# Mixing stage: gates of branch b as a phase of their own, output projection in two parts

### Which function is being tuned?

```python
for l in range(DEPTH):
    ...
    o_a = swa_attention(...)                       # 512 wide
    o_b = gla_attention(...)                       # 4 heads of 256
    o_b = rmsnorm(o_b, gla_out_norm[l]...)
    o_b = o_b * jax.nn.silu(r_b)
    y_a = o_a @ w_proj_a[l]
    y_b = o_b @ w_proj_b[l]
    merged = jax.nn.sigmoid(gate_a) * y_a + jax.nn.sigmoid(gate_b) * y_b
    x = x + merged @ w_out[l]
    ...
```

### Which lines change?

The pairs `gb` become two phases of eight slabs each: `gb` (all gate tiles of branch b) and `pb` (all its projections). The eight sigmoids are kept in `gate_b`, which lies where `gl_v` lay. A gate tile's bank is now freed by ScalarE. In the programs of ScalarE and VectorE the fill `a5` goes ahead of the first half of `ob`, and the second half of `ob` goes behind the second gate of `gb`. The merge adds (`conv`) directly behind its product, ahead of the split. The output projection runs the first seven blocks of its tiles 0 and 1, then the eighth block of both, then tiles 2 to 7 as before.

```diff
@@ plan
-        add(f"b{n}_gb", f"b_gb_{n}", 0, 2 * KD, D)
+        add(f"b{n}_gb", f"b_gb_{n}", 0, KD, D)
+        add(f"b{n}_pb", f"b_pb_{n}", 0, KD, D)
@@ tile_plan: who frees the banks
-        elif phase.endswith("_ga") or phase.endswith("_gb"):
+        elif phase.endswith("_ga"):
             add(phase, "v" * 2 * KD)
-        elif phase.endswith("_r"):
+        elif phase.endswith("_pb"):
+            add(phase, "v" * KD)
+        elif phase.endswith("_r") or phase.endswith("_gb"):
             add(phase, "a" * KD)
@@ build
+        gate_b = gl_v[:].rearrange("p t (f u) -> p (t f) u", u=T)
@@ mix_pe
             for j in range(KD):
-                bank_free(pe, o0 + 2 * j)
-                multiply(pe, s0 + 2 * j, o0 + 2 * j, h_hi, h_lo)
-                bank_free(pe, o0 + 2 * j + 1)
+                bank_free(pe, o0 + j)
+                multiply(pe, s0 + j, o0 + j, h_hi, h_lo)
+            s0, o0 = start[f"b{n}_pb"], first_tile[f"b{n}_pb"]
+            for j in range(KD):
+                bank_free(pe, o0 + j)
                 if j == 0:
                     pe.wait_ge(mix_ready, 2 * KD * n + KD)
-                multiply(pe, s0 + 2 * j + 1, o0 + 2 * j + 1, ob_hi, ob_lo)
+                multiply(pe, s0 + j, o0 + j, ob_hi, ob_lo)
+
+        def mix_out_pe(pe, n):
+
+            s0, o0 = start[f"b{n}_out"], first_tile[f"b{n}_out"]
+            for first, end in ((0, KD - 1), (KD - 1, KD)):
+                for j in range(2):
+                    if first == 0:
+                        bank_free(pe, o0 + j)
+                        pe.wait_ge(lo_ready, s0 + j + 1)
+                    for b in range(first, end):
+                        w = slice(b * P, (b + 1) * P)
+                        pe.wait_ge(mix_ready, 2 * KD * n + KD + b + 1)
+                        mm = three(pe, psum[(o0 + j) % 4][:, 0:T], w_hi[(s0 + j) % RING][:, w], w_lo[(s0 + j) % RING][:, w],
+                                   mg_hi[:, b, :], mg_lo[:, b, :], b == 0, b == KD - 1)
+                    if end == KD:
+                        mm.then_inc(slab_used, 1)
+            for j in range(2, KD):
+                bank_free(pe, o0 + j)
+                multiply(pe, s0 + j, o0 + j, mg_hi, mg_lo)
@@ mix_act
+            fill_act(act, n, "a", 5)
             ob_act(act, n, 0)
             root_act(act, n, 1)
-            fill_act(act, n, "a", 5)
             fill_act(act, n, "a", 6)
-            ob_act(act, n, 1)
             fill_act(act, n, "a", 7)
             s0, o0 = start[f"b{n}_gb"], first_tile[f"b{n}_gb"]
             for j in range(KD):
-                act.wait_ge(slab_used, s0 + 2 * j + 1)
-                act.wait_ge(*freed_by(o0 + 2 * j - 3))
-                act.activation(gate[j % 2][:], psum[(o0 + 2 * j) % 4][:, 0:T], ACT.Sigmoid).then_inc(mix_sig, 1)
-                split_hi(act, s0 + 2 * j + AHEAD)
-                split_hi(act, s0 + 2 * j + 1 + AHEAD)
+                if j == 0:
+                    act.wait_ge(gl_pv, GLA_HEADS * (n + 1))
+                if j == 2:
+                    ob_act(act, n, 1)
+                act.wait_ge(slab_used, s0 + j + 1)
+                act.activation(gate_b[:, j, :], psum[(o0 + j) % 4][:, 0:T], ACT.Sigmoid).then_inc(freed_a, 1)
+                split_hi(act, s0 + j + AHEAD)
+            s0 = start[f"b{n}_pb"]
+            for j in range(KD):
+                split_hi(act, s0 + j + AHEAD)
                 act.wait_ge(mix_sum, KD * n + j + 1)
                 act.activation(mg_hi[:, j, :], conv[j % 2][:], ACT.Copy).then_inc(mix_hi, 1)
@@ mix_dve
+            fill_dve(dve, n, "a", 5)
             ob_dve(dve, n, 0)
-            fill_dve(dve, n, "a", 5)
+            fill_dve(dve, n, "a", 6)
             inv_dve(dve, n, 1)
-            fill_dve(dve, n, "a", 6)
-            ob_dve(dve, n, 1)
             fill_dve(dve, n, "a", 7)
             s0, o0 = start[f"b{n}_gb"], first_tile[f"b{n}_gb"]
             for j in range(KD):
-                k = s0 + 2 * j
-                split_lo(dve, k + AHEAD)
-                dve.wait_ge(mix_sig, 2 * KD * n + KD + j + 1)
-                dve.wait_ge(slab_used, k + 2)
-                dve.tensor_tensor(prod[j % 2][:], psum[(o0 + 2 * j + 1) % 4][:, 0:T], gate[j % 2][:], ALU.mult)\
-                    .then_inc(freed_v, 2)
-                split_lo(dve, k + 1 + AHEAD)
-                dve.wait_ge(*freed_by(o0 + 2 * j + 1))
-                dve.tensor_tensor(conv[j % 2][:], half_a[:, j, :], prod[j % 2][:], ALU.add).then_inc(mix_sum, 1)
+                if j == 2:
+                    ob_dve(dve, n, 1)
+                split_lo(dve, s0 + j + AHEAD)
+            s1, o1 = start[f"b{n}_pb"], first_tile[f"b{n}_pb"]
+            for j in range(KD):
+                dve.wait_ge(*freed_by(o0 + j))
+                dve.wait_ge(slab_used, s1 + j + 1)
+                dve.tensor_tensor(prod[j % 2][:], psum[(o1 + j) % 4][:, 0:T], gate_b[:, j, :], ALU.mult).then_inc(freed_v, 1)
+                dve.wait_ge(*freed_by(o1 + j))
+                dve.tensor_tensor(conv[j % 2][:], half_a[:, j, :], prod[j % 2][:], ALU.add).then_inc(mix_sum, 1)
+                split_lo(dve, s1 + j + AHEAD)
                 dve.wait_ge(mix_hi, 2 * KD * n + KD + j + 1)
                 dve.tensor_tensor(mg_lo[:, j, :], conv[j % 2][:], mg_hi[:, j, :], ALU.subtract).then_inc(mix_ready, 1)
@@ TensorE's program
                 mix_pe(pe, n)
-                pe.wait_ge(mix_ready, 2 * KD * (n + 1))
-                linear_pe(pe, f"b{n}_out", mg_hi, mg_lo)
+                mix_out_pe(pe, n)
```

More of the change, by code:

```diff
@@ L198, in arrays @@
         out[f"b_ga_{n}"] = pairs(tiles(ga), short)
-        out[f"b_gb_{n}"] = pairs(tiles(gb), tiles(a["w_proj_b_2"][n]))
+        out[f"b_gb_{n}"] = tiles(gb)
+        out[f"b_pb_{n}"] = tiles(a["w_proj_b_2"][n])
         out[f"b_out_{n}"] = tiles(a["w_out_2"][n])
@@ L1854, in fill_dve @@
                 split_lo(dve, k + AHEAD)
-                dve.wait_ge(mix_sig, 2 * KD * n + j + 1)
+                dve.wait_ge(mix_sig, KD * n + j + 1)
                 dve.wait_ge(slab_used, k + 2)
```

### What does the profiler show before the change?

One profiled execution on the slowest core, in us unless ns is written; L12 is line 12 of the kernel. 1 busy time (PEld: TensorE's weight loads), 2 busy tenths in 40 slices (PEclk: granted clock), 3 DMA queues, 4 the chain that ended last, 5 costly groups with the idle time before them and its releaser, 6 DMA issues.

```text
span 2694.3 us, 48971 instructions
## 1 busy us (share of the span) xinstructions
PE 2484.7 (92%) x19596; PEld 2339.4 (87%) x19596; DVE 1757.8 (65%) x2528; ACT 1423.8 (53%) x2261; POOL 269.3 (10%) x192
## 2 busy tenths in 40 slices
PE   5798998999999978679999989999999998998999
PEld 2674677999999977679999978989999998898999
DVE  6876755766766667867666554676666655566765
ACT  6465654765754744347555435455545543444553
POOL 2340000000001045620000000000000010000000
PEclk8998988999999998889999978999999998899999
DMA  7664412556555522125555622445565562245554
GB/s 293 229 240 171 141 63 95 187 183 209 199 189 175 170 95 91 66 78 190 202 202 193 208 99 71 172 157 172 193 205 195 191 214 79 87 157 172 174 200 141
DMA packets 114365, 441.09 MB, mean 164 GB/s; under 512 B 6832, under 2 KB 7856, under 8 KB 113712
## 3 DMA queue, kind: packets, MB, share of 16 engines
q1 hardware_dynamic: 114224, 439.15, 47.4%
HBM read 438.07 MB, written 1.05 MB: 163 GB/s over the span
## 4 chain that ended last, share of the span: by engine, by line
PE 81%; DVE 9%; ACT 5%; issue 3%; DMA 2%; POOL 1%; SPq 0%; ACTq 0%; DVEq 0%; POOLq 0%
PE bank L472 23%; PE bank L474 22%; PE bank L473 22%; PE bank L1223 3%; DVE w_lo L463 2%; PE bank L1238 2%; DMA raw<-in_ada 2%; ACT w_hi L454 1%; PE bank L1225 1%; PE bank L1246 1%; PE bank L1500 1%; DVE hx_rp L1599 1%; PE bank L568 1%; PE bank L1915 1%; PE bank L569 1%
## 5 line engine op out<-in xcount | busy, mean ns | idle before, releaser
L463 DVE TENSOR_TENSOR w_lo<-raw,w_hi 128x1024 fp32r<-128x1024 f32 (+2 forms) x730 | 886.8, 1221 | 515.5 <-ACT w_hi L454 514.0
L472 PE MATMUL bank<-h_hi,w_hi 128*128 128x256 f32 x3808 | 1090.7, 286 | 43.4 <-DVE h_lo L729 14.9
L473 PE MATMUL bank<-h_lo,w_hi 128*128 128x256 f32 x3808 | 1070.2, 281 | 0.0
L474 PE MATMUL bank<-h_hi,w_lo 128*128 128x256 f32 x3808 | 1069.6, 281 | 0.0
L454 ACT ACTIVATE w_hi<-raw 128x1024 fp32r<-128x1024 f32 (+2 forms) x730 | 746.0, 1029 | 398.9 <-PE bank L474 393.3
L472 PEld LDWEIGHTS bank<-h_hi,w_hi 128*128 128x128 f32 x3808 | 732.8, 192 | 56.1 <-issue 29.3
L473 PEld LDWEIGHTS bank<-h_lo,w_hi 128*128 128x128 f32 x3808 | 734.2, 193 | 1.3 <-issue 0.7
L474 PEld LDWEIGHTS bank<-h_hi,w_lo 128*128 128x128 f32 x3808 | 733.2, 193 | 0.0
L472 PE MATMUL bank<-act_hi,w_hi 128*128 128x256 f32 x1232 | 340.4, 276 | 0.0
L474 PE MATMUL bank<-act_hi,w_lo 128*128 128x256 f32 x1232 | 340.1, 276 | 0.0
L473 PE MATMUL bank<-act_lo,w_hi 128*128 128x256 f32 x1232 | 340.0, 276 | 0.0
(11 more groups left out here) (290 smaller groups left out, 3287.9 us busy)
## 6 DMA issues: line engine op xcount, KB each, us to landing
raw<-in_b_up SPq DMA_DIRECT2D x88, 1024.0 KB, 4.9
raw<-in_up SPq DMA_DIRECT2D x66, 1024.0 KB, 4.9
raw<-in_ada SPq DMA_DIRECT2D x48, 1024.0 KB, 5.0
raw<-in_b_down SPq DMA_DIRECT2D x48, 1024.0 KB, 4.9
raw<-in_down SPq DMA_DIRECT2D x36, 1024.0 KB, 4.9
raw<-in_hg_x SPq DMA_DIRECT2D x16, 1024.0 KB, 4.9
raw<-in_b_gla SPq DMA_DIRECT2D x16, 1024.0 KB, 4.9
raw<-in_b_ga SPq DMA_DIRECT2D x16, 1024.0 KB, 4.9
```

Source lines behind the costliest of these rows:

```text
L463: dve.tensor_tensor(w_lo[k % RING][:, 0:width], raw[p % RAW][:, place, 0:width], w_hi[k % RING][:, 0:width], ALU.subtract).then_inc(lo_rea ...
L472: pe.matmul(out_ap, a_hi, b_hi, start=start, stop=False)
L473: pe.matmul(out_ap, a_hi, b_lo, start=False, stop=False)
L474: return pe.matmul(out_ap, a_lo, b_hi, start=False, stop=stop)
```

### How fast was the old version?

| what | value |
|---|---|
| median of three runs | 2694.71 us |
| the profiled execution: its own time | 2696.1 us |
| its span | 2694.3 us |
| TensorE matmul, busy | 2484.7 us (92%) |
| VectorE, busy | 1757.8 us (65%) |
| ScalarE, busy | 1423.8 us (53%) |
| mean granted TensorE clock | 0.951 |
| chain that ended last | TensorE 81%, VectorE 9%, ScalarE 5%, issue 3%, DMA 2% |

### What was predicted before the run?

TensorE was taken to bound the mixing stage; 9.6 us returned in the first layer and 8.6 in the second, 18.2 - 2 - 1 = 15.2 us (0.56%), giving 2679.5 us, range 2671 to 2688.

### What happened to the run time?

Faster: a run takes 0.5% less time than it did.

| what | before | after |
|---|---|---|
| median of five runs of each | 2693.79 us (2692.27 to 2696.62) | 2682.05 us (2677.38 to 2682.29) |
| the profiled execution: its own time | 2696.1 us | 2682.05 us |
| its span | 2694.3 us | 2680.3 us |
| mean granted clock | 0.951 | 0.952 |

The ratio is 0.995, with a 95% interval of 0.9936 to 0.9965: the change makes the kernel 11.7 us faster by the medians, and some 9 to 17 us by the interval.

A forecast was written before the change was run, and what follows sets the result against it.

The forecast's parts named there:

- The wait on `ob` goes: First projection of branch b: TensorE's wait of 2.6 us (1.6 us in the second layer) should go, eight gate tiles standing between.
- the 1.7 us of low clock behind this wait in the second layer: Mixing stage, behind the wait on `ob`: about 1.7 us lost to a granted clock of 0.83, counted in each layer.
- The wait on the last merged block goes: Output projection: 3.6 us of wait and 1.7 us of low clock return per layer, covered by 42 matmuls on ready blocks.
- The wait among the gate tiles of branch a stays: Last gate tiles of branch a: the 3.8 us wait stays, one pair later, perhaps a microsecond longer in each layer.
- Gate tiles 2 and 6 lose half a microsecond a layer: Branch b's gates: reciprocal and second half of `ob` leave splits barely in time, costing another half microsecond a layer.
- the strongest way to a slower time: Branch b's gates: two new 4 us stalls per layer with low clock, first wait 2 us longer; about 2703 us; slower 0.05.

### Why the prediction held, and where terms were off

The main cause of the gain is two waits of TensorE taken away in each of the two layers, 11.4 us in all, with the low clock that followed three of these four. The stage from the first root of branch b's norm to the norm behind the output projection took 102.4 and 100.8 us before and 92.9 and 93.6 us after, 16.7 us less; the medians went from 2693.79 to 2682.05 us, 11.7 us less.

**The wait on `ob` goes.** Forecast: the first projection of branch b, which waited 2.6 us (1.6 us in the second layer) for the normalised `ob`, finds it ready, since eight gate tiles now stand between. It did. Before, the profile puts this wait down to "issue"; the timeline shows what it was. VectorE's last piece of `ob` ended at 1783.90 + 0.99 = 1784.89 us, and the matmul began 0.1 us later (first VectorE, then TensorE, kernel before):

```profile
1783.90 0.99 DVE L2121 TENSOR_TENSOR ob_lo<-prod,ob_hi 128x256 fp32r<-128x256 f32 x2
```

```profile
1784.99 0.55 PE L472 MATMUL bank<-ob_hi,w_hi 128*128 128x256 f32 x1 [2.62 <-issue]
```

After, the last piece ended at 1796.5 us and its first matmul ran at 1805.2 us, 8.7 us to spare. With the gates' phase, the moved fills and the new order of the merge but the old output projection, the stages were 6.0 us shorter than before; the forecast for the gates' part was 2.6 + 1.7 + 1.6 + 1.7 us less 3 us, 4.6 us. The 6.0 us are no clean price of this wait, as the wait on the last merged block shrank in the same kernel, by 0.9 us a layer.

One term of that forecast was wrong: the 1.7 us of low clock behind this wait in the second layer. The forecast had read this low clock behind the wait of the first layer and charged it in both. In the second layer of the kernel before, the first matmul on `ob` follows a wait of 1.55 us, and the window around it has a granted clock of 1.00 (the last three values of a window are clock, DMA share and GB/s); the low clock ahead of it belongs to the wait among branch a's gates, and that in the last two lines to the wait on the last merged block.

```profile
2442.31 0.36 PE L472 MATMUL bank<-ob_hi,w_hi 128*128 128x256 f32 x1 [1.55 <-issue]
```

```profile
2430.00:2440.00 10.00, 9.08 (x55) 9.08 (x56) 9.86 (x14) 2.79 (x5) 0.00 (x0) 0.66 0.45 135
2440.00:2450.00 10.00, 8.45 (x75) 8.28 (x74) 8.09 (x14) 6.62 (x11) 0.00 (x0) 1.00 0.53 185
...
2480.00:2490.00 10.00, 6.35 (x47) 6.15 (x46) 4.64 (x8) 3.11 (x5) 0.00 (x0) 0.90 0.64 208
2490.00:2500.00 10.00, 10.00 (x84) 10.00 (x83) 6.61 (x9) 5.44 (x10) 1.97 (x2) 0.93 0.20 66
```

**The wait on the last merged block goes.** Forecast: 3.6 us of pause and 1.7 us of low clock return in each layer, because TensorE has 42 matmuls on blocks that are ready. It did: with the two-part output projection alone on the kernel before, the stages were 11.2 us shorter, 10.6 us by the forecast. In the changed kernel those 42 matmuls take 4.8 us (1827.0 to 1831.8 us), and the last block was there at 1829.9 us. The merge's new order, the sum directly behind its product, does not remove this wait: with the output projection put back it was 2.7 us.

**The wait among the gate tiles of branch a stays.** Forecast: it is a chain through ScalarE that the change leaves whole, and grows by perhaps a microsecond. It stayed, now at the first gate tile of branch b, and grew from 3.8 to 4.6 us. With gate pair 5 of branch a put back behind the first half of `ob` it was 3.8 us again, and the stages of that one execution were 1.0 us shorter in both layers together: this move of the change costs 0.8 us of wait a layer, and little in all. With ScalarE's second root of branch b's norm and its table loads put ahead of pair 5, where ScalarE sat idle for 3.9 us, the wait fell to 1.5 us, and the kernel took 2672.94 us, against 2696.19 us for the kernel before run beside it. In the Trainium skill, the page "ScalarE: Activation LUTs", section "What ACT_TABLE_LOAD costs", gives 1283 ns for a load and about 2.66 us for a switch with its drain. This trace has 1.28 us for the load and 1.3 us from the end of the activation ahead to the start of the one behind it (1775.75 to 1777.06 us); the measurement decides, and two switches and the root make 3.3 us.

**Gate tiles 2 and 6 lose half a microsecond a layer.** This step failed: the changed kernel shows no wait of TensorE from the first gate tile of branch b, where the 4.6 us lie, to the output projection's end. It was a term of 1.0 us in all, and measured nothing. Nor did the reciprocal and the second half of `ob` make the two new stalls of some 4 us a layer that the forecast named as the strongest way to a slower time. The long wait ahead hid what there was: the bank of gate tile 2 came free at 1787.96 us, and the tile began at 1788.93 us. With the root moved and the wait ahead cut to 1.2 us, TensorE did wait 0.3 us at tile 2 in each layer.

**The sum.** 15.2 us were forecast: 18.2 us of waits and low clock given back, less 3 us. The stages gave 16.7 us and the medians 11.7 us, so that the time came out near the forecast is in part luck. In the two traces the waits fell by 9.8 us (19.0 to 9.2 us): 11.4 us came back, and the wait that stayed grew by 0.8 us a layer, where 1 us was charged. The low clock fell by 5.1 us by the windows (10.2 to 5.1 us), three stretches of 1.7 us where the forecast counted four. So 1.7 us were counted too many, and 1.0 us for stalls that did not come and 0.4 us for the growth were charged too many; these nearly cancel. The 1.8 us that the stages gave beyond 9.8 + 5.1 us have no term in the forecast. Some 0.9 us of them comes from low clock that now falls inside the wait that stayed, where it slows no matmul: during that wait of the second layer the granted clock was 0.74, and 0.87 before. The rest is not traced. First a window of the first layer of the kernel before, whose low clock lies behind the wait among branch a's gates, then two of the second layer of the changed kernel, around the wait that stayed:

```profile
1770.00:1780.00 10.00, 6.40 (x41) 6.40 (x42) 7.98 (x7) 4.63 (x7) 0.00 (x0) 0.83 0.33 104
```

```profile
2420.00:2430.00 10.00, 5.37 (x43) 5.17 (x43) 5.57 (x12) 8.45 (x12) 0.00 (x0) 0.83 0.26 102
2430.00:2440.00 10.00, 10.00 (x76) 10.00 (x75) 8.95 (x9) 3.16 (x5) 0.00 (x0) 0.83 0.59 200
```

The medians gained 5.0 us less than the stages. 2.3 us of that is the kernel before, whose profiled execution took 2696.1 us against a median of 2693.79 us. The rest lies outside the stages: 3.5 us were lost ahead of the first mark, and 0.9 us won between the stages. The first matmul of a feed-forward's down projection, far ahead of the changed stages, ran at 585.9 us in the kernel before and 589.5 us in the changed one (first and last starts in the line). First the kernel before, then the changed one:

```profile
L472 PE MATMUL bank<-act_hi,w_hi x1232: 276/276/469, 585.9 to 2690.6; 128*128 128x256 f32 x176
```

```profile
L476 PE MATMUL bank<-act_hi,w_hi x1232: 276/276/470, 589.5 to 2676.5; 128*128 128x256 f32 x176
```

Over the six kernels with a trace this start spreads by 3.8 us: 585.9 and 586.6 us in the two with branch b's gates in pairs, 587.2 to 589.7 us in the four with the gates' phase. So it may be chance of one execution or come with the change; no run here tells which, as each kernel has one trace.

### What carries over to other kernels?

A wait at a seam between two phases goes when independent work of the same engine is put between producer and consumer, or when the consumer starts on the parts that are ready: count the matmuls that can run, and compare their time with the length of the chain that they must cover. Price such a wait with its low clock: here the clock added 1.7 and 3.1 us to pauses of 2.7 us, and nothing to one of 1.6 us. Where one engine runs its work in order, moving another step past a chain only moved the wait here (3.8 us became 4.6 us); taking the steps that need not be in the chain out of it, a root between two table loads, shortened it to 1.5 us.

### What did the hardware show?

The low clock behind a pause was not of one length. With the output projection put back, the same pause of 2.7 us was followed by 3.1 us of loss in the first layer and 1.7 us in the second, and the 1.6 us pause of the kernel before, in its second layer, by none. Matmuls began 0.21 us apart behind it, and 0.11 us apart at full clock, the two levels of 1.2 and 2.4 GHz. In the Trainium skill, "TensorE: Matmul & The Clock Gate", section "What's actually happening", has the clock at only these two levels, and the spacing agrees: shares such as 0.83 and 0.69 are mixtures of the two over the 10 us of a row. The pauses of 1.2 and 0.3 us that were left with the root moved had a granted clock of 1.00 in all windows around them, so there the low clock, 1.7 us in the first layer and 3.4 us in the second by the windows of the changed kernel, was gone as well.
